# Plain f32 loads in one queue, with casts on three engines, in the prologue of an encoder layer

**Trace summary.** How to read it: one execution, slowest core, us unless ns; L and a number is a source line. 1 busy time by engine, 2 the same in 40 slices (tenths; PEclk the granted TensorE clock), 3 DMA queues, 4 the chain that set the end, 5 groups by cost and what they waited for, 6 DMA issues and landing times.

```text
span 549.3 us, 12686 instructions; the slowest of 8 cores (543.4 to 549.3 us)
## 1 busy us (share of the span) xinstructions
PE 437.3 (80%) x4044; PEld 221.1 (40%) x4102; DVE 299.5 (55%) x655; ACT 410.3 (75%) x736; POOL 165.1 (30%) x118
## 2 busy tenths in 40 slices
PE   0146489798888888888898888898888978799994
PEld 0042155454344444444444444444443434444441
DVE  0354548876026655556555556555556564356876
ACT  1300656335489999999999999999999999963442
POOL 1520798457101232322332322332321234220000
PEclk9999879999989999999999999999998998999998
DMA  7899769541901122122322122122127394979993
GB/s 108 208 155 220 150 212 208 158 148 43 163 1 32 30 43 46 30 50 41 49 43 46 30 50 41 30 43 47 30 33 134 59 117 70 122 149 323 330 342 153
DMA packets 77875, 58.83 MB, mean 107 GB/s; under 512 B 55138, under 2 KB 69234, under 8 KB 77044
## 3 DMA queue, kind: packets, MB, share of 16 engines
q1 hardware_dynamic: 67060, 36.42, 27.0%
q0 software_dynamic: 10752, 21.60, 22.4%
HBM read 48.12 MB, written 10.50 MB: 107 GB/s over the span
## 4 chain that ended last, share of the span: by engine, by line
PE 34%; ACT 21%; issue 18%; DMA 15%; DVE 6%; POOL 5%; SPq 1%; ACTq 1%; DVEq 0%; POOLq 0%
ACT big L864 13%; PE psum L760 10%; DMA big<-x 6%; PE psum L647 6%; ACT big L878 6%; PE psum L662 5%; PE psum L706 5%; DMA big<-w_ada 4%; DMA big<-big 4%; PE psum L629 2%; PE psum L734 2%; PE psum L593 1%; DVE big L1091 1%; POOL big L491 1%; POOL big L480 1%
## 5 line engine op out<-in xcount | busy, mean ns | idle before, releaser
L864 ACT ACTIVATE big<-psum 128x1024 bf16<-128x1024 f32 x256 | 272.5, 1219 | 5.8 <-PE psum L648 5.7
L491 POOL TENSOR_TENSOR big<-big 128x1536 bf16<-128x1536 f32 (+1 forms) x32 | 84.5, 2640 | 219.9 <-DVE big L1105 219.9
L1091 DVE CUSTOM_DVE_ANT_0 big<-psum,big 128x384 f32<-128x384 f32 (+1 forms) x128 | 76.7, 600 | 109.6 <-PE psum L734 109.3
L647 PE MATMUL psum<-big 64*128 64x512 bf16 x256 | 96.0, 381 | 40.9 <-ACT big L864 33.6
L878 ACT ACTIVATE big<-big 128x384 f32<-128x384 f32 (+1 forms) x128 | 103.3, 807 | 0.4 <-DVE big L1091 0.4
L648 PE MATMUL psum<-big 64*128 64x512 bf16 x256 | 98.1, 390 | 0.0
L662 PE MATMUL psum<-big 128*128 128x65 bf16 x2048 | 86.0, 195 | 0.3 <-ACT big L864 0.2
L662 PEld LDWEIGHTS psum<-big 128*128 128x128 bf16 x2048 | 70.5, 98 | 36.2 <-issue 36.1
L706 PE MATMUL psum<-big 128*128 128x512 bf16 x308 | 82.2, 384 | 2.8 <-issue 0.4
L647 PEld LDWEIGHTS psum<-big 64*128 64x128 bf16 x256 | 23.0, 93 | 123.7 <-issue 123.6
L760 PE MATMUL psum<-big 128*128 128x512 bf16 x250 | 55.3, 379 | 0.9 <-issue 0.6
(11 more groups left out here) (112 smaller groups left out, 523.6 us busy)
## 6 DMA issues: line engine op xcount, KB each, us to landing
big<-x SPq DMA_DIRECT2D x24, 512.0 KB, 8.6
out<-big SPq DMA_DIRECT2D x15, 512.0 KB, 5.8
big<-w_ada POOLq DMA_DIRECT2D x6, 1024.0 KB, 11.2
big<-x POOLq DMA_DIRECT2D x8, 512.0 KB, 9.5
big<-w_col POOLq DMA_DIRECT2D x13, 256.0 KB, 8.8
big<-big SPq DMA_DIRECT2D x80, 32.0 KB, 3.9
scr<-row POOLq DMA_DIRECT2D x1, 2048.0 KB, 23.3
big<-w_out POOLq DMA_DIRECT2D x8, 256.0 KB, 5.1
```

The lines of the kernel that those rows point to most:

```text
L491: e.tensor_tensor(out=P4[hb][:, :, jsl], in0=s4[hb][:, :, jsl], in1=den[:, i0:i0 + 4].unsqueeze(2).broadcast_to([128, 4, 128 * (c1 - c0)]) ...
L647: e.matmul(bank(sL), QKA[lo, 4, ksl], QKA[lo, hp, qsl], start=True, stop=True)
L864: e.activation(out=PT[i % 4], in_=psum[:, sL:sL + 2, :], func=AF.Exp, scale=0.125).then_inc(s_exp, 1)
L1091: e.tensor_tensor_reduce(out=s4[hb][:, h % 4, jsl], in0=bank(7)[:, 0:128 * (c1 - c0)], in1=BT[:, h, jsl], scale=-0.125, scalar=nsink[:, h: ...
```

**Timings so far.**

| | before |
|---|---|
| median of 3 executions | 552.42 us (551.96 to 560.62) |
| profiled execution, its own time | 550.81 us |
| its span, slowest core (range over 8 cores) | 549.3 us (543.4 to 549.3) |
| busy share PE / VectorE / ScalarE / GpSimd | 80% / 55% / 75% / 30% |
| loads by the casting software queue | 10752 packets, 21.60 MB written, 22.4% of 16 engines |
| loads and stores by the hardware queue | 67060 packets, 36.42 MB, 27.0% of 16 engines |

**Reference program.**

```python
mod = silu(c) @ w_ada + b_ada                  # 1024 x 3072
shift, scale, gate = split(mod, 3)
h = rms_norm(x, g_pre) * (1 + scale) + shift
qa, ka, va, ga, qb, kb, vb, gb = split(h @ w_in)
qa, ka = axial_rope(rms_norm(qa)), axial_rope(rms_norm(ka))
oa = global_attention(qa, ka, va) * silu(ga)   # 8 heads, 2 kv heads
ob = window_attention(qb, kb, vb, rel_table, sink) * silu(gb)
y = concat(oa, ob) @ w_out
out = x + gate * rms_norm(y, g_post)
```

**Modification.** Four w_ada blocks and the columns of k, q and v are loaded as f32 by the queue of SyncE, into regions that are used later (hT, gates), and cast to bf16 by engines: the w_ada blocks on VectorE into two buffers used in turn (3/8 of the last block on ScalarE), k on VectorE, the first half of q on ScalarE, the second half of q and v on GpSimd. Twelve of the sixteen x tiles come by the same queue, eight of them between and behind the weights, and GpSimd issues only the last four. The first turning of x tiles on TensorE moves between the second and the third block of w_ada. The result for the table of relative positions (frow) is computed earlier on VectorE.

```diff
--- before.py
+++ after.py
@@ -179,7 +179,11 @@
         assert sm[0] <= o_SM + 1024
 
 
-        wab = [bf16v(o_G + i * 2048, 2048).rearrange("p (k n) -> p k n", k=8) for i in range(4)]
+        wa32 = [f32v(o, 4096).rearrange("p (k n) -> p k n", k=8) for o in (o_G, o_G + 4096, o_hT, o_hT + 4096)]
+        wk32 = f32v(o_G + 5120, 1024).rearrange("p (k n) -> p k n", k=8)
+        wq32 = [f32v(o, 2048).rearrange("p (k n) -> p k n", k=8) for o in (o_G + 6144, o_G)]
+        wv32 = f32v(o_G + 2048, 2048).rearrange("p (k n) -> p k n", k=8)
+        wab = [bf16v(o_B + 3584 + i * 2048, 2048).rearrange("p (k n) -> p k n", k=8) for i in range(2)]
         xt = [f32v(o_QB + i * 1024, 1024) for i in range(7)] + [f32v(o_BT + 1544, 1024)]
         NXT = len(xt)
         cosT = f32v(o_A, 2048)
@@ -243,6 +247,7 @@
         d_out = [sem(f"d_out{i}") for i in range(3)]
 
         s_init, s_cexp, s_cact, s_mod, s_a1 = sem("s_init"), sem("s_cexp"), sem("s_cact"), sem("s_mod"), sem("s_a1")
+        s_wc, s_wx, s_wk, s_wq0, s_wq1, s_wv = sem("s_wc"), sem("s_wx"), sem("s_wk"), sem("s_wq0"), sem("s_wq1"), sem("s_wv")
         s_sq1, s_ln1, s_rstd, s_xn, s_T, s_hT = sem("s_sq1"), sem("s_ln1"), sem("s_rstd"), sem("s_xn"), sem("s_T"), sem("s_hT")
         s_rtab, s_brow, s_frow, s_nsink = sem("s_rtab"), sem("s_brow"), sem("s_frow"), sem("s_nsink")
         s_rmm, s_rsq, s_rss, s_rln, s_rrq = sem("s_rmm"), sem("s_rsq"), sem("s_rss"), sem("s_rln"), sem("s_rrq")
@@ -333,15 +338,23 @@
             e.dma_start(out=rel33, in_=rel_d).then_inc(d_rel, 16)
             e.dma_start(out=oh, in_=onehot_d).then_inc(d_oh, 16)
             e.dma_start(out=madd, in_=madd8_d).then_inc(d_madd, 16)
-            for tb in range(4):
+            e.dma_start(out=sinkb, in_=bass.AP(sink_d.tensor, 0, [[0, 128], [1, 8]])).then_inc(d_sink, 16)
+            for cb in range(4):
+                e.dma_start(out=wa32[cb], in_=wada_v[cb]).then_inc(d_wada[cb], 16)
+                for tb in ((0, 1), (2, 3), (), ())[cb]:
+                    e.dma_start(out=xt[tb], in_=x_v[tb]).then_inc(d_xt[tb], 16)
+            e.wait_ge(s_wc, 2)
+            e.dma_start(out=wk32, in_=wk_d.rearrange("p (k n) -> p k n", k=8)).then_inc(d_wk, 16)
+            for i in range(2):
+                e.dma_start(out=wq32[i], in_=wq_d[i].rearrange("p (k n) -> p k n", k=8)).then_inc(d_wq[i], 16)
+            for tb in range(4, 8):
                 e.dma_start(out=xt[tb], in_=x_v[tb]).then_inc(d_xt[tb], 16)
-            e.dma_start(out=sinkb, in_=bass.AP(sink_d.tensor, 0, [[0, 128], [1, 8]])).then_inc(d_sink, 16)
-            e.wait_ge(d_wada[1], 16)
+            e.dma_start(out=wv32, in_=wv_d.rearrange("p (k n) -> p k n", k=8)).then_inc(d_wv, 16)
+            e.wait_ge(s_xn, 4)
+            for tb in range(8, 12):
+                e.dma_start(out=xt[tb - 8], in_=x_v[tb]).then_inc(d_x2[tb - 8], 16)
             e.wait_ge(s_frow, 1)
             e.dma_start(out=row_t.ap(), in_=frow).then_inc(d_row, 16)
-            e.wait_ge(d_wada[3], 16)
-            for tb in range(4, NXT):
-                e.dma_start(out=xt[tb], in_=x_v[tb]).then_inc(d_xt[tb], 16)
             for r in range(12):
                 sp_shuffle(e, r, r // 3)
             e.dma_start(out=GG[0:1, :], in_=gpost_d).then_inc(d_gpost, 16)
@@ -393,24 +406,18 @@
 
         def pool_program(e):
             e.dma_start(out=cbf, in_=cbf_d).then_inc(d_cbf, 16)
-            for cb in range(4):
-                if cb == 1:
-                    e.wait_ge(d_xt[2], 16)
-                e.dma_start(out=wab[cb], in_=wada_v[cb]).then_inc(d_wada[cb], 16)
-            e.dma_start(out=Wqkv[:, :, 0:128], in_=wk_d.rearrange("p (k n) -> p k n", k=8)).then_inc(d_wk, 16)
-            for i in range(2):
-                e.dma_start(out=Wqkv[:, :, 128 + 256 * i:384 + 256 * i], in_=wq_d[i].rearrange("p (k n) -> p k n", k=8)).then_inc(d_wq[i], 16)
             e.wait_ge(d_rope, 16)
             for tab, a0 in ((cosT, 0), (sinT, 96)):
                 e.tensor_tensor(out=tab.rearrange("p (r c) -> p r c", r=32), in0=ropec[:, a0:a0 + 32].unsqueeze(2).broadcast_to([128, 32, 64]),
                                 in1=ropec[:, a0 + 32:a0 + 96].unsqueeze(1).broadcast_to([128, 32, 64]), op=ALU.mult).then_inc(s_rtab, 1)
-            e.wait_ge(d_xt[7], 16)
-            e.dma_start(out=Wqkv[:, :, 640:896], in_=wv_d.rearrange("p (k n) -> p k n", k=8)).then_inc(d_wv, 16)
-            e.wait_ge(s_xn, 4)
-            for tb in range(8, 12):
-                e.dma_start(out=xt[tb - 8], in_=x_v[tb]).then_inc(d_x2[tb - 8], 16)
+            e.wait_ge(d_wq[1], 16)
+            e.tensor_copy(out=Wqkv[:, :, 384:640], in_=wq32[1]).then_inc(s_wq1, 1)
             pool_rope(e, 0)
             pool_rope(e, 1)
+            e.wait_ge(d_wv, 16)
+            e.wait_ge(s_radd, 4)
+            e.tensor_copy(out=Wqkv[:, :, 640:896], in_=wv32).then_inc(s_wv, 1)
+            e.wait_ge(s_wv, 1)
             pool_xn(e, 1, (0, 1, 2, 3), 1)
             pool_rope(e, 2)
             e.wait_ge(s_xn, 8)
@@ -497,14 +504,17 @@
             e.wait_ge(d_oh, 16)
             e.matmul(bank(6, slice(0, 8)), rel33, oh, start=True, stop=True).then_inc(s_brow, 1)
             e.wait_ge(d_cbf, 16)
-            pe_transpose(e, 0, (0, 1, 2, 3))
             e.wait_ge(s_cact, 4)
             for cb in range(4):
-                e.wait_ge(d_wada[cb], 16)
+                if cb == 2:
+                    pe_transpose(e, 0, (0, 1, 2, 3))
+                e.wait_ge(s_wc, cb + 1)
+                if cb == 3:
+                    e.wait_ge(s_wx, 1)
                 for j in range(4):
                     fc = cb * 4 + j
                     for kc in range(KC):
-                        mm = e.matmul(bank(7)[:, fc:fc + 1], wab[cb][:, kc, j * 128:(j + 1) * 128], cact_bf[:, kc:kc + 1],
+                        mm = e.matmul(bank(7)[:, fc:fc + 1], wab[cb % 2][:, kc, j * 128:(j + 1) * 128], cact_bf[:, kc:kc + 1],
                                       start=(kc == 0), stop=(kc == KC - 1))
                 mm.then_inc(s_mod, 1)
             e.wait_ge(s_frow, 1)
@@ -575,9 +585,9 @@
             ba, bb = rope_banks(r)
             tsl = slice(nt * 512, (nt + 1) * 512)
             if r == 0:
-                e.wait_ge(d_wk, 16)
+                e.wait_ge(s_wk, 1)
             if r in (1, 2):
-                e.wait_ge(d_wq[r - 1], 16)
+                e.wait_ge((s_wq0, s_wq1)[r - 1], 1)
             if r >= 2:
                 e.wait_ge(s_rt, n_rt(r - 1))
                 e.wait_ge(s_rsq, r - 1)
@@ -605,7 +615,7 @@
 
         def pe_v(e, i):
             if i == 0:
-                e.wait_ge(d_wv, 16)
+                e.wait_ge(s_wv, 1)
                 e.wait_ge(s_a1, 1)
             if i >= 1:
                 e.wait_ge(s_vev, i)
@@ -767,6 +777,11 @@
             e.activation(out=e_sb, in_=c_sb, func=AF.Exp, scale=-1.0).then_inc(s_cexp, 1)
             e.wait_ge(s_init, 5)
             act_x(e, 0, (0, 1, 2, 3))
+            e.wait_ge(d_wada[3], 16)
+            e.wait_ge(s_mod, 2)
+            e.activation(out=wab[1][:, 5:8, :], in_=wa32[3][:, 5:8, :], func=AF.Copy).then_inc(s_wx, 1)
+            e.wait_ge(d_wq[0], 16)
+            e.activation(out=Wqkv[:, :, 128:384], in_=wq32[0], func=AF.Copy).then_inc(s_wq0, 1)
             act_rope_sq(e, 0)
             act_rope_sq(e, 1)
             act_rope_rq(e, 0)
@@ -896,14 +911,20 @@
             e.tensor_tensor(out=cact_f, in0=c_sb, in1=e_sb, op=ALU.mult).then_inc(s_cact, 1)
             e.wait_ge(s_cact, 3)
             e.tensor_copy(out=cact_bf, in_=cact_f).then_inc(s_cact, 1)
+            e.wait_ge(s_brow, 1)
+            e.wait_ge(d_madd, 16)
+            e.scalar_tensor_tensor(out=frow, in0=bank(6, slice(0, 8)), scalar=8.0, in1=madd, op0=ALU.mult, op1=ALU.add).then_inc(s_frow, 1)
+            dve_cast(e, 0)
+            dve_cast(e, 1)
             e.wait_ge(s_rstd, 1)
             for i in range(4):
                 e.tensor_scalar_mul(out=xn[i], in0=xt[i], scalar1=rstd1[:, i:i + 1]).then_inc(s_xn, 1)
+            dve_cast(e, 2)
+            dve_cast(e, 3)
+            e.wait_ge(d_wk, 16)
+            e.tensor_copy(out=Wqkv[:, :, 0:128], in_=wk32).then_inc(s_wk, 1)
             e.wait_ge(d_sink, 16)
             e.tensor_scalar(out=nsink, in0=sinkb, scalar1=-1.0, scalar2=1.0, op0=ALU.mult, op1=ALU.mult).then_inc(s_nsink, 1)
-            e.wait_ge(s_brow, 1)
-            e.wait_ge(d_madd, 16)
-            e.scalar_tensor_tensor(out=frow, in0=bank(6, slice(0, 8)), scalar=8.0, in1=madd, op0=ALU.mult, op1=ALU.add).then_inc(s_frow, 1)
             e.wait_ge(s_mod, 4)
             e.wait_ge(d_bada, 16)
             e.wait_ge(d_gpre, 16)
@@ -992,6 +1013,13 @@
                 y2 = ytile[yi][:, usl].rearrange("p (k w) -> p k w", k=2)
                 e.tensor_tensor(out=y2, in0=y2, in1=xr[xi][:, 2 * u:2 * u + 2, :], op=ALU.add).then_inc(s_yadd, 1)
 
+        def dve_cast(e, cb):
+            ks = slice(0, 8 if cb < 3 else 5)
+            e.wait_ge(d_wada[cb], 16)
+            if cb >= 2:
```

(7 more changed lines are left out.)

**Predicted.** The prediction took loading to bound the kernel until the first attention products, through w_ada, x4 to x7 and later x12 to x15. Of about 6 us gained it counted 5.5 us: 552.4 - 5.5 = 547 us, range 541 to 553.

**After the run.** Run time went down by 0.52%.

The changed kernel takes 549.78 us (median of 8, 549.35 to 550.66) against 552.64 us before; the ratio is 0.9948 with an interval of 0.9929 to 0.9968. It is 2.9 us faster, about half of the 5.5 us in the sum.

The account below looks back on a forecast made before the run.

Parts of the forecast that it names:

- the 5.5 us in the sum: Whole kernel: of the prologue gain of about 6 us, 5.5 us counted, since TensorE is nearly full from there.
- GpSimd's first two rope stages some 7 us earlier: Prologue on GpSimd: no longer held by the wait for x7 and five load issues, it starts these some 7 us earlier.
- The casts on GpSimd: Prologue on GpSimd: two casts of 2048 elements, about 2.2 us each, at 1.1 us per tile of its scalings.
- w_ada at 39 us instead of 44.5 us: Prologue loads: w_ada and four x tiles, 10.5 MB in 32 us from about 7 us on, so w_ada lands near 39 us.
- the modulation 4 us earlier: Prologue, behind w_ada and its last cast: shift and scale complete some 4 us earlier.
- the assumed 330 GB/s: Prologue loads: rate of the new plain f32 queue, perhaps 330 GB/s, against roughly 300 GB/s of f32 read by casting loads.
- The cast: VectorE, behind the landing of w_ada: the last cast of 2560 elements takes 1.6 us, the price of plain loads.
- The scaling of x4 to x7 6 us earlier: Prologue: the scaled tiles x4 to x7 end near 66 us instead of 72.0 us.
- What is gained there reaches the end, by way of x12 to x15: Prologue into attention: x12 to x15 issued and landed about 6 us earlier; attention, held by ScalarE, is untouched.
- The feared side: Prologue: queue no faster than w_ada was, GpSimd casts hold VectorE; modulation 3 us later, kernel 557 us; no separate chance given.

**Why the change brought 2.9 us, and where the prediction was off.**

**The main cause.** The kernel became faster because GpSimd no longer waits for x7 and no longer issues five loads ahead of its first rope sums. With every plain load and cast kept and only that wait and those issues (w_v and x8 to x11, which then also land later) put back on GpSimd, the kernel took 555.05 us, ratio 1.0038 to the kernel before, against 549.78 us and 0.9948 for the change: 0.9% of 553 us, some 5 us, which is more than the whole gain. In that kernel the chain of waits passes x4 to x7 and then GpSimd on all eight cores, and the late loads on none. The rest of the change, without this, costs 2 us.

**GpSimd's first two rope stages some 7 us earlier: right for the first, 5 us for the second.** The first sum moved from 60.4 to 53.2 us in the median core. The casts on GpSimd were put at 2.2 us each and took 1.89 us.

**w_ada at 39 us instead of 44.5 us, and the modulation 4 us earlier: this step failed.** The modulation (shift and scale complete) came 0.5 us earlier in the median core, at 44.7 us instead of 45.3 us. The gain in landing was mis-sized: in the median core the last block landed at 41.6 us instead of 43.9 us, 2.3 us earlier and not 5.5 us. The loads ran near the assumed 330 GB/s, but at full rate only from some 9 us on, where 7 us had been assumed, and the 44.5 us were those of one of the later cores. The cast was sized about right: from that landing to the modulation 3.15 us passed on the slowest core (last cast 1.50 us, 32 matmuls 0.99 us, and the handing over between engines), 1.8 us more than before, where 1.6 us had been put in. So the cast takes back most of what the plain load gains.

Over all kernels, the three with casting loads of w_ada had the modulation at 45.3, 46.5 and 45.4 us in the median core, the four with plain loads at 44.7, 46.0, 45.2 and 46.2 us: no clear difference. The slowest core had it at 47.6 to 47.9 us with casting loads, and at 45.3 to 47.4 us with plain ones. The time is that of the slowest core; what this is worth by itself no run isolates.

**The scaling of x4 to x7 6 us earlier: half of that.** With the modulation nearly in place the second rope sum came 5 us earlier and the scaling, behind the cast of v, 3.2 us. Taking that cast off GpSimd left the time at 549.64 us, since the scaling then waited for ScalarE.

**What is gained there reaches the end, by way of x12 to x15: the gain did, on another way.** The load of x12 was issued 3.2 us earlier, the first exp of attention came 3.0 us earlier, and the kernel is 2.9 us shorter. But in the changed kernel the chain of waits passes x12 to x15 on no core. Some 9 us behind x12, GpSimd issues a copy of the table of relative positions within DRAM, which takes 23 to 25 us, and stands idle for it 6.0 to 8.4 us on every core (4.0 to 7.3 us before) ahead of its next rope sums. In all seven kernels the first exp follows 41 to 42 us behind the end of this wait in the median core. On four of the eight cores the chain passes this copy (on one before), so it likely carries part of the gain; no run moves it, and its price is open.

So the mechanism, GpSimd set free ahead of its sums, was right; the term that was mis-sized is the earlier modulation, 0.5 us for 4 us, and with it the sum. The range of 541 to 553 us was wide enough to hold a kernel without any gain.

**The feared side, casts that hold VectorE and a queue no faster, at 557 us: it didn't happen.** The casts of a whole w_ada block took 2.29 us each, and the four scalings of x tiles fell from 11.26 to 2.74 us. Before, GpSimd built its rope tables beside them, from 24.2 to 31.4 us; the first scaling took 9.27 us and ended at 31.9 us, the other three took 0.74 us each. After, the tables were built from 5.7 to 12.9 us, long before the scalings. The Trainium skill (SBUF — State Buffer, SBUF: two separate sides) says that VectorE in its two-port modes and GpSimd share a pair of ports, which one instruction holds to its end while the other engine waits; the two traces agree, with 9.27 us beside GpSimd and 0.74 us without.

**What stays open.** With casting loads kept, GpSimd freed and x8 to x11 held back until v had landed, the kernel took 551.41 us, ratio 0.9968 (0.9930 to 1.0006). That much may be had without plain loads, but the interval includes none, and whether the other 1 us or so comes from the single queue isn't settled.

**What to carry to other kernels.**

Look at what an engine that issues loads has to compute behind them: a wait for a load and five issues ahead of its sums were worth some 5 us here, while loads without the cast brought the modulation 0.5 us forward in the median core. Keep loads that are needed in an order in one queue, or hold the later ones back: freeing the engine with two queues side by side made the kernel slower (557.86 us), since plain loads ran beside a casting load that was needed first, and holding four of them back gave 551.41 us. And compare all cores, not the one that the page shows, before pricing a load.

**What the runs showed of the hardware.**

A casting load beside plain loads falls far behind. With casting loads kept and GpSimd freed, both queues had work from 50 to 58 us on core 4. The casting queue moved 518 packets and the plain one 567, about one for one, but 0.26 MB against 2.06 MB: a casting packet held 0.5 KB and a plain one 3.6 KB. The Trainium skill (DMA: Bandwidth & Descriptors, Queues, rings and completion order) says that an engine goes round the queues that have work, packet by packet; the trace agrees, with 518 and 567 packets. With w_ada alone as plain f32, the k columns (0.5 MB of f32) took 10.6 us from issue to landing behind 2 MB of x tiles, and from 44 to 50 us the casting queue moved 0.03 MB against 1.97 MB. Why its packets came so late there the runs don't show.

Casting loads also took uneven times over the cores: the last three w_ada blocks took 20.4 to 24.0 us from issue to landing in the kernel before, by the chains of the eight cores, and the plain stream to the last block 31.0 to 32.2 us in the changed kernel. The modulation spread over 4.6 to 5.7 us between cores in the three kernels that load w_ada by casting, and over 1.3 to 2.7 us in the four that load it as f32. Since the order of the loads differs too, the runs don't show that the cast alone makes it uneven.
